# A layer norm's variance summed one token per partition, with short constant products between the sums

## The diff under test

The layer norm joins the norms whose sums lie one token per partition. Each tile of squares is now the weight operand, in four blocks of 128 tokens, against one column of ones: four products of one column per tile, summed over tiles into four columns of a bank. Root and reciprocal are of 128x4. Four products then spread the reciprocals over all partitions into 128x512 of a bank, from which VectorE scales. A constant product of 256 columns follows each tile's sums, two more follow the last, and of the seven constant products of 512 columns four are left, behind the spread. The wait for the second part of the constants moves ahead of the sums.

```diff
+CONV_LN = 8
-TOKEN_NORMS = [MIX0, MIX_POST, FFN_PRE, FFN_POST]
+TOKEN_NORMS = [MIX0, CONV_LN, MIX_POST, FFN_PRE, FFN_POST]
...
+            def short_products(bank, n):
+
+                for _ in range(n):
+                    nc.tensor.matmul(bank[:, 0:2 * P], ident, cmat[:, 0:2, :].rearrange("p a b -> p (a b)"), start=True, stop=True)
...
             pe.wait_ge(fvec_made, 3)
+            pe.wait_ge(const2_in, 16)
             for n, m in enumerate(LN_SUMS):
                 if m == LN_PAIR:
                     pe.wait_ge(xc_made, DT + 1)
                 else:
                     pe.wait_ge(xc_sq, m + 1)
-                nc.tensor.matmul(PS[1][:], ones, LN_SQ[m % 4], start=(n == 0), stop=(n == len(LN_SUMS) - 1)).then_inc(ln_var_ready, 1)
-            pe.wait_ge(const2_in, 16)
-            idle_products(PS[2], 7)
+                for b in range(4):
+                    last = nc.tensor.matmul(PS[1][:, b:b + 1], tokens(LN_SQ[m % 4], b), ones[:, 0:1], start=(n == 0 and b == 0),
+                                            stop=(n == len(LN_SUMS) - 1 and b == 3))
+                last.then_inc(ln_var_ready, 1)
+                short_products(PS[2], 1)
+            short_products(PS[2], 2)
+            pe.wait_ge(ln_r, 1)
+            token_spread(PS[3], r_ps)
+            idle_products(PS[2], 4)
             linear("pw2", HID_hi, HID_lo, ready=after(ln_lo_made, 0))
...
             act.wait_ge(ln_var_ready, len(LN_SUMS))
-            nc.scalar.activation(STD[:], PS[1][:], ACT.Sqrt, bias=epst[:], scale=1.0 / D_MODEL).then_inc(ln_std, 1)
+            nc.scalar.activation(STD4[:], PS[1][:, 0:4], ACT.Sqrt, bias=epst[:], scale=1.0 / D_MODEL).then_inc(ln_std, 1)
...
             dve.wait_ge(ln_std, 1)
-            nc.vector.reciprocal(T_g[:], STD[:]).then_inc(ln_r, 1)
-            dve.wait_ge(ln_r, 1)
+            nc.vector.reciprocal(R4[:], STD4[:]).then_inc(ln_r, 1)
+            dve.wait_ge(r_ps, TOKEN_NORMS.index(CONV_LN) + 1)
 
             def ln_scale(m):
 
-                nc.vector.tensor_tensor(CV[:, m, :], CV[:, m, :], T_g[:], ALU.mult).then_inc(ln_scaled, 1)
+                nc.vector.tensor_tensor(CV[:, m, :], CV[:, m, :], PS[3][:], ALU.mult).then_inc(ln_scaled, 1)
```

## The program it belongs to

```python
def layernorm(x, g, b):
    x32 = x.astype(jnp.float32)
    mu = jnp.mean(x32, axis=-1, keepdims=True)
    xc = x32 - mu
    var = jnp.mean(xc * xc, axis=-1, keepdims=True)
    y = xc * lax.rsqrt(var + EPS) * g.astype(jnp.float32) + b.astype(jnp.float32)
    return y.astype(x.dtype)

def conformer_conv(h, w_pw1, b_pw1, w_dw, b_dw, ln_g, ln_b, w_pw2, b_pw2):
    ...
    u = jax.nn.silu(layernorm(u, ln_g, ln_b))
    return u @ w_pw2 + b_pw2
```

## Where the time went without the edit

| | |
|---|---|
| median of three runs | 1793.45 us |
| profiled execution, time | 1792.65 us |
| its span in the profile | 1790.9 us |
| TensorE (PE) busy | 1748.3 us, 98% |
| VectorE (DVE) busy | 1009.5 us, 56% |
| ScalarE (ACT) busy | 713.8 us, 40% |
| mean granted TensorE clock | 0.992 of full speed |
| share of PE in the chain that ended last | 81% |

### Profiler output for the unedited kernel

How to read it: one execution, slowest core, us unless ns; L and a number is a source line. 1 busy time by engine, 2 the same in 40 slices (tenths; PEclk the granted TensorE clock), 3 DMA queues, 4 the chain that set the end, 5 groups by cost and what they waited for, 6 DMA issues and landing times.

```text
span 1790.9 us, 20904 instructions
## 1 busy us (share of the span) xinstructions
PE 1748.3 (98%) x7994; PEld 1381.4 (77%) x7994; DVE 1009.5 (56%) x1256; ACT 713.8 (40%) x1047; POOL 269.3 (15%) x200
## 2 busy tenths in 40 slices
PE   8998999999999999999999999999999999999997
PEld 6875888888888777788888888766557778888886
DVE  6995554424444555754424444469846677537753
ACT  6876432212223343432212233464654454314431
POOL 0994100000001000200000004672201200000001
PEclk8999999999999999999999999999999999999998
DMA  4210322312231311232222222423212122312221
GB/s 184 95 51 24 123 94 94 129 71 94 94 129 71 125 49 52 89 109 107 103 79 95 108 105 82 148 79 110 89 46 73 59 83 102 121 71 94 102 98 47
DMA packets 28053, 164.62 MB, mean 92 GB/s; under 512 B 4512, under 2 KB 5676, under 8 KB 11597
## 3 DMA queue, kind: packets, MB, share of 16 engines
q1 hardware_dynamic: 24800, 157.06, 25.1%
q10 hardware_dynamic: 3180, 6.60, 1.1%
HBM read 156.28 MB, written 4.47 MB: 90 GB/s over the span
## 4 chain that ended last, share of the span: by engine, by line
PE 81%; DVE 8%; issue 5%; ACT 3%; POOL 2%; DMA 0%; ACTq 0%; DVEq 0%; POOLq 0%
PE PS L632 25%; PE PS L634 25%; PE PS L633 25%; DVE W_lo L1908 1%; ACT W_hi L1184 1%; PE PS L1069 1%; DVE SSUM L2374 1%; POOL CV L1784 1%; DVE WK L2333 1%; POOL ISC L1853 1%; DVE PS L2510 1%; DVE X L2513 0%; PE PS L1080 0%; DVE TOP L2331 0%; PE PS L875 0%
## 5 line engine op out<-in xcount | busy, mean ns | idle before, releaser
L632 PE MATMUL PS<-H_hi,W_hi 128*128 128x512 f32 x1600 | 639.2, 399 | 9.1 <-DVE H_lo L1920 3.4
L634 PE MATMUL PS<-H_hi,W_lo 128*128 128x512 f32 x1600 | 624.3, 390 | 0.0
L633 PE MATMUL PS<-H_lo,W_hi 128*128 128x512 f32 x1600 | 623.7, 390 | 0.0
L1184 ACT ACTIVATE W_hi<-W_raw 128x2048 fp32r<-128x2048 f32 (+2 forms) x130 | 262.7, 2020 | 672.3 <-PE PS L634 672.3
L632 PEld LDWEIGHTS PS<-H_hi,W_hi 128*128 128x128 f32 x1600 | 300.8, 188 | 96.0 <-issue 27.8
L1908 DVE TENSOR_TENSOR W_lo<-W_raw,W_hi 128x2048 fp32r<-128x2048 f32 (+2 forms) x130 | 333.6, 2566 | 60.2 <-ACT W_hi L1184 59.9
L634 PEld LDWEIGHTS PS<-H_hi,W_lo 128*128 128x128 f32 x1600 | 300.6, 188 | 63.9
L633 PEld LDWEIGHTS PS<-H_lo,W_hi 128*128 128x128 f32 x1600 | 301.1, 188 | 59.1 <-issue 1.2
L1743 POOL TENSOR_TENSOR SSUM<-SSUM,SQ 128x512 f32<-128x512 f32 x43 | 63.6, 1480 | 1340.1 <-ACT SQ L1227 1338.7
L632 PE MATMUL PS<-HID_hi,W_hi 128*128 128x512 f32 x640 | 249.5, 390 | 1.5 <-DVE HID_lo L2029 1.4
L633 PE MATMUL PS<-HID_lo,W_hi 128*128 128x512 f32 x640 | 249.0, 389 | 0.0
(11 more groups left out here) (310 smaller groups left out, 1514.5 us busy)
## 6 DMA issues: line engine op xcount, KB each, us to landing
W_raw<-in_inp SPq DMA_DIRECT2D x13, 1024.0 KB, 4.8
W_raw<-in_pw SPq DMA_DIRECT2D x11, 1024.0 KB, 4.8
W_raw<-in_gu0a SPq DMA_DIRECT2D x11, 1024.0 KB, 4.8
W_raw<-in_gu0b SPq DMA_DIRECT2D x11, 1024.0 KB, 4.8
W_raw<-in_gu1a SPq DMA_DIRECT2D x11, 1024.0 KB, 4.8
W_raw<-in_gu1b SPq DMA_DIRECT2D x11, 1024.0 KB, 4.8
W_raw<-in_gu2a SPq DMA_DIRECT2D x11, 1024.0 KB, 4.8
W_raw<-in_gu2b SPq DMA_DIRECT2D x11, 1024.0 KB, 4.8
```

Source lines behind the costliest of these rows:

```text
L632: nc.tensor.matmul(dst[:], wh, x_hi[:, k, :], start=(k == first), stop=False)
L633: nc.tensor.matmul(dst[:], wh, x_lo[:, k, :], start=False, stop=False)
L634: return nc.tensor.matmul(dst[:], wl, x_hi[:, k, :], start=False, stop=(k == last))
L1184: nc.scalar.activation(W_hi[b][:, 0:n], W_raw[b][:, 0:n], ACT.Copy).then_inc(w_hi, 1)
```

## Expected

TensorE was taken as the path: sums end 2.3 us later, 0.75 more is exposed, the new form gains 1.5, and first scaling comes 0.5 to 1.5 later; forecast 1794.5 us, 1.0 above before, range 1791.9 to 1797.4.

## On the chip

The kernel needs nearly the same time, 0.41% more.

With the change the kernel took 1799.87 us (median of eight runs, 1798.23 to 1803.05; two more, the profiled one among them, took 1803.35 and 1804.24) against 1792.97 us before in the same comparison: a ratio of 1.0041, 95% interval 1.003 to 1.0052, so 6.9 us slower. The profiled execution lies above the median, so its trace shows a larger loss than the usual run. A few runs lie some 17 to 20 us above the others of their kernel; in the one of them that was traced a single VectorE subtraction early in the program took 22.97 us, where it takes 3.27 in the kernel before, and such runs are not compared.

The account below looks back on a forecast made before the run.

Parts of the forecast that it names:

- TensorE paces the sums, and a shift there reaches the end: Layer norm sums: TensorE, not ScalarE, sets their pace; a later start of the second pointwise product reaches the end nearly whole.
- A tile's sums take 0.95 us against 0.88 for the wide form, and a short product 0.44: Layer norm sums: eight one-column passes about 0.95 us per tile, two wide passes 0.88, short product 0.44; sums end 2.3 later.
- the prediction's way to a time not above before: Layer norm: short products cost little more than the weight loads they hide among, spread takes 1.0; time about 1792.6 us.
- Root and reciprocal of four columns and the spread replace 4.15 us: Between last sum and first scaling: root and reciprocal 0.56 plus spread 2.03, 2.6 in place of 4.15, a gain of 1.5.
- So 0.5 to 1.5 us slower in sum: First scaling in the layer norm: at 173.3 to 174.3, which is 0.5 to 1.5 us later than before.
- The clock as a slow tail, 4 to 6 us: Layer norm sums and idle products: if passes go at 0.60 instead of 0.44 each, the loss is 4 to 6 us.

## Afterwards

### Why the prediction was wrong

The change made the kernel 6.9 us slower (1792.97 to 1799.87 us) because TensorE's granted clock fell from 2.4 to 1.2 GHz while it formed the new sums, products of one column each. In the trace of the changed kernel the clock is 1.00 until the first tile's sums, and 0.50 from 163 us to near 183, where the spread (the products that put the reciprocals on all partitions) ends; before the change it was 1.00 all the while. At the lower clock one tile with its short product (256 constant columns) takes 2.56 us, and the seven tiles' sums last 16.72 us in place of 6.87. The strongest evidence is one program that ran both ways. With a wide constant product (512 columns) in place of the short one between two tiles' sums, the run in which the clock held took 1795.74 us, with 17.10 us from the first sum to the first product of the next layer; in a run in which it fell that stretch took 28.72, and the undisturbed runs of that kernel lie either near 1796 or near 1807.5 us. (The traced run with the fall was itself late, but before the layer norm.)

The Trainium skill, page "TensorE: Matmul & The Clock Gate", Part 1 (The HAM clock gate), says that the clock follows how busy the array has been of late and that the moment at which it rises varies from run to run. On the second this case's traces agree: in two traces of the changed kernel it rose near 183.1 and near 184.3 us, in the first just as the wide products began, in the second 1.3 us later. On the first they do not settle it: from 165 to 180 us TensorE's records show it busy all the time, at a clock of 0.50.

Point by point:

- *TensorE paces the sums, and a shift there reaches the end.* Right. Of the 11.6 us between the two profiled executions 10.2 arose between the first sum and the first product of the next layer. A shift of 2 us can still be lost in the scatter of single runs: with short products put between the old wide sums the stretch was 1.97 us longer, and that run took 1792.72 us, as the traced one of the kernel before (1792.65).
- *A tile's sums take 0.95 us against 0.88 for the wide form, and a short product 0.44.* Right at full clock: with two wide products between the sums the clock held and a tile's sums took 0.95, and short products between the old wide sums took 0.43 each. The 0.95 counts an overlap with the next product: in sequence a tile's eight passes cost 0.89 (1.75 a tile less 0.86 for the wide product). At the lower clock they cost 1.70 and a short product 0.86 on top, 2.56 in all. So the short products did not hide among the sums' weight loads, which was the prediction's way to a time not above before.
- *Root and reciprocal of four columns and the spread replace 4.15 us.* Right where the clock holds: 2.32 us from the last sum to the first scaling, three short products included, with a spread of 1.05, at the low end of the 2.3 to 3.3 that the forecast comes to. At the lower clock the same takes 4.49 and gives back nothing.
- *So 0.5 to 1.5 us slower in sum.* Slightly too much at full clock. From the run in which the clock held, 17.10 less six times 0.43 for the narrower products is 14.5 us, against 14.26 before: an estimate of 0.3 us slower for the change without the fall. The kernel with two wide products between the sums gives the same, 22.24 less six times 1.29. By this estimate nearly all of the 6.9 us is the clock.
- *The clock as a slow tail, 4 to 6 us.* This is the step that failed. The forecast's sum rested on prices at full clock; the lower clock stood beside it as a slow tail, with no reason given why it should stay away. The prices came from a later norm of the kernel before, which had gone through its one-column sums at full clock. That norm has 24 such passes, this one has 56, and there the clock was down directly behind the sums, as these windows of the kernel before show (clock: third number from the end):

```profile
1398.00:1402.00 4.00, 3.43 (x27) 2.87 (x26) 2.85 (x5) 2.79 (x4) 0.00 (x0) 1.00 0.01 2
1402.00:1404.00 2.00, 2.00 (x9) 2.00 (x10) 1.69 (x2) 0.00 (x0) 0.00 (x0) 0.51 0.00 0
1404.00:1406.00 2.00, 2.00 (x4) 0.74 (x4) 1.93 (x3) 0.45 (x1) 0.00 (x0) 0.63 0.48 115
```

The spread there, from 1401.97 on, took 2.03 us, which was read as the upper end of a price and was the lower clock. In the trace of the changed kernel the same spread, at full clock, took 1.16. In all ten runs of the changed kernel the mean granted clock was 0.984 to 0.989, in those of the kernel before, 24 on one chip, 0.989 to 0.993. The size given to the tail was also too small: it was scaled by 0.60 to 0.44 from a stretch in which the clock was already coming back (0.63 from 1404 to 1406), while at the lower clock all the way the passes take about twice as long (1.70 in place of 0.89 for a tile's eight).

The short products between the sums did not keep the clock up. Left out, with the rest of the change in place, the kernel took 1795.61 us, still slower than before: the clock fell later, near 165.3, and the six products' 0.86 us each were saved. Put between the wide sums of the kernel before they left the clock at 1.00 and made the sums 1.97 us longer. With one wide product between the sums the clock held in some runs and not in others; with two it held in the traced run, and all five runs lay within 1799.61 to 1801.85; but then the constant work costs what the fall did.

Left open: both traced runs of the changed kernel (1804.24 and 1803.23 us) lie above its median and show an early fall. That runs near the median lose less because their clock falls later, or returns earlier, is likely from their mean clock (0.987 to 0.988 in most) but was not traced. In six of the seven traced runs without the late subtraction the time outside the stretch was 1778.3 to 1779.8 us (1776.5 in the seventh); by that, an estimate, the stretch takes 20 to 22 us in a run at the median. Open too is what in the one-column sums lets the clock fall: their single column, their weight loads, and the 1.54 us for which TensorE waits before the first sum were not varied one by one. That wait alone does not do it, since it stands in the kernel before as well.

### What to carry to other kernels

A price read from a trace holds for the clock at which it was read: look at the granted clock of the stretch behind the row, and check it before a pass that varies between two values, as a spread of 1.16 or 2.03 us, is put down to scatter. Where wide products on the critical path are replaced by many one-column products, forecast both clocks, each with its own sum. A constant product put in to hold the clock is on the path itself, so it has to be weighed against what the fall costs.

### What the runs showed of the hardware

The clock fell although TensorE's records left no gap: from 165 to 180 us of the changed kernel matmul records cover all 15 us and weight loads 13.9, at a granted clock of 0.50. Sums of one column and short products did not bring it back in that time, and neither did one wide product between two tiles' sums, in a run that stayed at 0.50 from 180 to near 203.9. It came back in the spread or up to 1.3 us into the wide products behind it: within the spread in that run, near 183.1 and 184.3 in the two traces of the changed kernel, where the wide products began at 183.0, and near 175.5 with nothing between the sums, where they began at 175.05. What brings it back is not shown.
